# A third buffer for the router scores that ScalarE stores

**Trace summary.** The page is one execution under the profiler, slowest core; times in us unless marked ns, Lnnn a source line. Parts: engine busy times, 40 slices in busy tenths (PEclk is TensorE's granted clock), DMA queues, the critical chain, the costliest instruction groups (busy, mean ns, idle before and its releaser), DMA issues.

```text
span 4377.5 us, 41689 instructions
## 1 busy us (share of the span) xinstructions
PE 3971.2 (91%) x12950; PEld 2142.1 (49%) x12950; DVE 2958.2 (68%) x6616; ACT 1038.8 (24%) x2316; POOL 1533.4 (35%) x1524
## 2 busy tenths in 40 slices
PE   6999998899999988789885999999999999999993
PEld 1444446666655555556453444444444444444441
DVE  0111116733325897689477799999999989987788
ACT  0111112334411155577561011111111111111110
POOL 0000000100000015105116666566656666566563
PEclk8999998679999999899997999999999999999996
DMA  8111125612246349658568999999999999999996
GB/s 304 70 53 50 54 84 150 193 56 78 68 130 215 110 151 375 219 173 293 207 216 340 357 393 399 389 392 401 401 390 377 376 382 379 368 396 397 362 393 230
DMA packets 558252, 1134.97 MB, mean 259 GB/s; under 512 B 44364, under 2 KB 305996, under 8 KB 552928
## 3 DMA queue, kind: packets, MB, share of 16 engines
q0 software_dynamic: 187312, 680.61, 40.4%
q1 hardware_dynamic: 355768, 408.99, 27.8%
q10 hardware_dynamic: 14976, 43.00, 2.5%
HBM read 1048.12 MB, written 84.33 MB: 259 GB/s over the span
## 4 chain that ended last, share of the span: by engine, by line
PE 40%; DVE 21%; DMA 8%; issue 5%; ACT 2%; POOL 2%; SPq 0%; DVEq 0%; ACTq 0%; POOLq 0%
PE tl_ps L2065 11%; PE tl_ps L2081 10%; DVE tl_ps L2367 9%; DMA big<-in_peer_u 5%; PE tl_ps L1907 5%; PE tl_ps L1977 4%; DVE late L2359 3%; PE tl_ps L1925 2%; PE tl_ps L1950 2%; DMA late<-in_peer_u,ids 1%; PE tl_ps L2057 1%; POOL late L1808 1%; PE tl_ps L2029 1%; PE tl_ps L1881 1%; DMA s_sc<-tl_route_or_g 1%
## 5 line engine op out<-in xcount | busy, mean ns | idle before, releaser
L2081 PE MATMUL tl_ps<-big 128*128 128x512 f32 x2048 | 907.8, 597 | 23.2 <-POOL big L1820 17.1
L2065 PE MATMUL tl_ps<-big 128*128 128x512 f32 x2048 | 910.6, 598 | 0.0
L1808 POOL DMA_INDIRECT late<-in_peer_u,ids x538 | 556.6, 1035 | 847.8 <-DVE late L2359 675.9
L1808 POOL DMA_INDIRECT late<-in_peer_v,ids x516 | 512.2, 993 | 448.0 <-DVE tl_ps L2367 223.0
L2081 PEld LDWEIGHTS tl_ps<-big 128*128 128x128 f32 x2048 | 382.1, 192 | 460.6 <-issue 441.8
L2065 PEld LDWEIGHTS tl_ps<-big 128*128 128x128 f32 x2048 | 383.5, 192 | 435.7 <-issue 435.7
L2367 DVE SCALAR_TENSOR_TENSOR tl_ps<-late,big,tl_ps 128x1024 f32<-128x1024 f32 x410 | 527.8, 1287 | 36.5 <-issue 0.3
L2359 DVE SCALAR_TENSOR_TENSOR late<-late,tl_ps 128x1024 f32<-128x1024 f32 x410 | 478.1, 1216 | 6.5 <-DMA late<-in_peer_u,ids 5.6
L1907 PE MATMUL tl_ps<-big 128*128 128x384 f32 x1152 | 398.9, 497 | 7.3 <-ACT tl_route_or_g L2144 4.9
L2266 ACT COPY big<-tl_ps 128x512 f32<-128x512 f32 x256 | 149.4, 584 | 911.4 <-PE tl_ps L2057 910.9
L387 PE MATMUL pj_ps_z<-big,late 128*128 128x512 f32 (+1 forms) x864 | 352.0, 567 | 8.7 <-DMA big<-in_w_in 8.0
(11 more groups left out here) (336 smaller groups left out, 4712.3 us busy)
## 6 DMA issues: line engine op xcount, KB each, us to landing
big<-in_peer_u SPq DMA_DIRECT2D x128, 512.0 KB, 7.3
big<-in_peer_v SPq DMA_DIRECT2D x128, 512.0 KB, 9.3
big<-in_w_merge SPq DMA_DIRECT2D x72, 512.0 KB, 4.1
s_g<-late ACTq DMA_DIRECT2D x32, 1024.0 KB, 6.2
tl_route_or_g<-s_g SPq DMA_DIRECT2D x32, 1024.0 KB, 27.8
big<-in_w_peer_q SPq DMA_DIRECT2D x48, 512.0 KB, 5.2
big<-in_w_branch SPq DMA_DIRECT2D x72, 256.0 KB, 4.5
late<-in_w_ada SPq DMA_DIRECT2D x8, 2048.0 KB, 8.0
```

The lines of the kernel that those rows point to most:

```text
L1808: nc.gpsimd.indirect_dma_start(ring[slot_of[n]], None, table[0], bass.IndirectOffsetOnAxis(ap=keep.ids[:, at:at + 1], axis=0)).then_inc(ro ...
L2065: mm = nc.tensor.matmul(ps_a, utt[:, s % 2, k, :], h2t[:, k, :], start=(k == 0), stop=(k == DC - 1))
L2081: mm = nc.tensor.matmul(ps_o[v % 2][:, b, :], w[:, slot, i * P:(i + 1) * P], vch[:, slot, b * 512:(b + 1) * 512], start=(c == 0), stop=(c ...
```

**Starting point.**

| | before |
|---|---|
| median of 3 runs | 4381.17 us (4378.67 to 4384.57) |
| the profiled execution, its own time | 4379.11 us |
| the profiled execution, its span | 4377.5 us |
| PE, DVE, ACT, POOL busy, share of the span | 91%, 68%, 24%, 35% |
| first query stage with its surroundings, 1316 to 1420 us: PE, DVE, ACT busy | 99.72, 53.79, 17.22 us |
| second, 1700 to 1885 us | 149.78, 121.78, 107.38 us |
| third, 2150 to 2320 us | 134.84, 129.74, 89.14 us |
| last stage, 2320 to 4377 us | 1894.38, 1805.20, 225.17 us |

**Reference program.**

```python
def peer(x, w_q, keys, u_tab, v_tab):
    B, S, D = x.shape
    T = B * S
    xt = x.reshape(T, D)
    q = (xt @ w_q).reshape(T, PEER_HEADS, 2, PEER_DK // 2)
    s = jnp.einsum('thpd,hpkd->thpk', q, keys, preferred_element_type=jnp.float32)
    v1, i1 = lax.top_k(s[:, :, 0], PEER_TOPK)
    v2, i2 = lax.top_k(s[:, :, 1], PEER_TOPK)
    ...
    def blk(args):
        xi, ii, gi = args
        act = jax.nn.gelu(jnp.einsum('tkd,td->tk', u_tab[ii], xi, preferred_element_type=jnp.float32))
        return jnp.einsum('tk,tkd->td', (gi * act).astype(x.dtype), v_tab[ii])
```

**Change tried.** There are three score buffers instead of two. The third is placed in columns 768 to 1023 of an existing region of 1024 columns, behind other small tiles. Tile number o uses buffer o mod 3, its store counts on semaphore o mod 3, and ScalarE waits, before it writes a buffer, for the store three tiles back instead of two. The PSUM banks that the scores come from stay two. The number of gathered rows that are used before the last stage stays 142.

```diff
-        sc = route_or_g[:, 6 * D + 4 * GN:6 * D + 4 * GN + 2 * 2 * P].rearrange("p (s n) -> p s n", s=2)
+        sc = [route_or_g[:, 6 * D + 4 * GN + a * P:6 * D + 4 * GN + (a + 2) * P] for a in (0, 2)] + [keep.spare[:, 6 * P:8 * P]]
...
-        st_sc = [sem(f"tl_st_sc{k}") for k in range(2)]
+        st_sc = [sem(f"tl_st_sc{k}") for k in range(3)]
...
-                sp.wait_ge(st_sc[o % 2], 16 * (o // 2) + 16)
+                sp.wait_ge(st_sc[o % 3], 16 * (o // 3) + 16)
...
-            for k in range(2):
-                sp.wait_ge(st_sc[k], 16 * TILES * PH // 2)
+            for k in range(3):
+                sp.wait_ge(st_sc[k], 16 * TILES * PH // 3)
...
-                    if o >= 2:
-                        act.wait_ge(st_sc[o % 2], 16 * (o // 2))
-                    nc.scalar.copy(sc[:, o % 2, :], ps[:, 1 + 2 * (o % 2), 0:2 * P]).then_inc(sc_done, 1)
+                    if o >= 3:
+                        act.wait_ge(st_sc[o % 3], 16 * (o // 3))
+                    nc.scalar.copy(sc[o % 3], ps[:, 1 + 2 * (o % 2), 0:2 * P]).then_inc(sc_done, 1)
                     act.wait_ge(sc_done, o + 1)
-                    act.dma_start(T["sc"][t, h], sc[:, o % 2, :]).then_inc(st_sc[o % 2], 16)
+                    act.dma_start(T["sc"][t, h], sc[o % 3]).then_inc(st_sc[o % 3], 16)
```

**Estimate beforehand.** The prediction took the chain of waits as the bound, 31 us at most, with other engines close behind. Gains of 12, 6 and 2 us made 20 us, from 4381 to 4361 us, 8 times in 10 between 4347 and 4375 us.

**After the run.** New time over old: 0.9916, so faster.

| | before | after |
|---|---|---|
| median | 4382.47 us (4 runs, 4378.67 to 4384.57) | 4345.15 us (4 runs, 4341.19 to 4348.69) |
| ratio | | 0.9916 (95% interval 0.9898 to 0.9933) |
| the profiled execution, its span | 4377.5 us | 4346.4 us |
| PE, DVE, ACT, POOL busy, share of the span | 91%, 68%, 24%, 35% | 91%, 68%, 24%, 35% |

TensorE and VectorE run the same instructions in the same order; ScalarE's differ only in the buffer that a third of the score copies go to.

The account below looks back on a forecast made before the run.

Parts of the forecast that it names:

- the wait for the store goes away with a third buffer: ScalarE's score copies in the three query stages: 85.5 us over 27 waits go, except a little in each stage's last two heads.
- the 6 us for the second query stage: Gain forecast for the second query stage, where the store held 6.7% of 185 us, or 12.4 us, of the chain.
- 31 us at most: Upper limit for the second and third query stages, from the store's chain shares of 12.4 us and 19.0 us.
- The third stage, 12 us,: Third query stage: 1.5 us gained for each of 8 heads, where the store held 11.2% of 170 us, or 19.0 us.
- other engines are close behind: In a third-stage cycle, a 4.54 us wait yields about 1 us at once, as another engine's work ends soon after.
- the engine named, VectorE with its one-hot rows: Third query stage: TensorE also needs these rows, done at 2212.01 us, against 2212.97 us for ScalarE's one-hot columns.
- The first stage, 2 us,: First query stage: 2 us gained at its end, since ScalarE has little else to do and TensorE runs on.
- the dense stage simply starts earlier: Dense stage behind the query stages: does the same work and should only start earlier.
- the 50 us feared from two more waits for table loads: Dense stage, strongest contrary case: two more table loads like one of 24.97 us on the chain, giving 4411 us; slower overall 0.05.

**Why the prediction was wrong.**

The forecast was 4361 us, 20 us faster, at the least 4347 us; measured were 4345.15 us, 37 us faster.

- **That the wait for the store goes away with a third buffer** was right: 85.5 us of waiting became 8.3 us.
- **The main cause of the 37 us** is this wait in ScalarE's in-order stream, above all in the second of three query stages. With the wait put back everywhere the kernel took 4378.23 us, as before; with it put back in the second stage alone 4366.13 us, in the third alone 4353.18 us, against 4345.15 us without it.
- **The step that failed is the 6 us for the second query stage.** It measured 23.8 us between its first and last score copy, and 21.0 us by putting the wait back. The prediction took the store's share of the chain there, 6.7% or 12.4 us, as the most that could be won, and about half of that as its gain. But that share counts only the store itself. The chain gave to TensorE and to "issue" what the late columns brought about: gaps of 2.4 and 2.8 us ahead of two gate products in a cycle, and behind them matmuls at the lower clock (granted clock 0.50, 1.2 GHz), a query unit in 7.18 us instead of 5.33. From the third head to the end of that stage, the mean granted clock rose from 0.88 to 0.98 and TensorE's work fell from 73.54 to 63.79 us.
- **How much of it is the clock:** with the wait kept and the idle time filled with useless matmuls, that stretch shrank from 104.8 to 94.2 us, and without the wait to 80.2 us. So some 11 us are the clock and 14 us the idle time itself, an estimate from traces of single executions. The traces of the kernels before and after split the same stretch alike, into 9.75 us of TensorE's work and 14.75 us of its idle time. Whole-kernel times do not separate the run with fills from that without.
- **That the second and third stage together could give "31 us at most"**, the sum of the store's two shares of the chain (12.4 and 19.0 us), failed for the same reason: they gave 32.8 us (23.8 + 9.0). That this is so close to 31 is chance: the second stage gave nearly twice its share, the third less than half.
- **The third stage, 12 us,** was 9.0 us (8.0 by putting the wait back). That other engines are close behind was right, and the size somewhat high: 1.1 us for each head instead of 1.5. But the engine named, VectorE with its one-hot rows, hardly limits the stage now: TensorE's matmuls wait for those rows for 0.5 us in all, and TensorE itself is at work for 92.50 of 99.3 us, against 94.11 of 108.3 before. The clock's part there differs from trace to trace: TensorE's work in the stage was 94.11 us at a mean granted clock of 0.98 before, but 99.14 us at 0.94 with the wait put back in this stage alone and 98.08 us at 0.95 with it put back everywhere, against 92.50 us at 1.00 without the wait. **The first stage, 2 us,** was 1.5 us.
- **That the dense stage simply starts earlier** held: 2066.6 us before and 2063.8 us after, and 2062.6 and 2064.2 us with the wait put back in the second and the third stage alone. Of the 50 us feared from two more waits for table loads, 2 us came: behind the last score copy TensorE waited for table loads 10 times, 71.6 us, before and 12 times, 73.7 us, after.
- What stays open: the medians differ by 37 us, the profiled executions by 31 us, and putting all waits back costs 33 us. The interval of the ratio allows 29 to 45 us, so no stage is named for those 4 to 6 us.

The lower clock is told by the Trainium skill too: "TensorE: Matmul & The Clock Gate", section "HAM oscillation — how this bites in real kernels", describes matmul loops whose waits between tiles let the clock fall, so that the loss is paid again at every tile. The traces agree: a mean granted clock of 0.88 from the third head of the second stage on with the wait, and 1.00 with the wait and the gaps filled by 8 products.

**What to carry to other kernels.**

A wait's share of the chain is not an upper bound for what its removal brings (here 12.4 us of the chain, 23.8 us won). Look at what comes right behind it in the same cycle: if matmuls there are slower than the same matmuls elsewhere (7.18 us beside 5.33 us), the wait also costs clock, and that cost stands under TensorE's name. And where one engine's in-order stream serves two paths, a buffer too few on the harmless path (storing scores) delays the other (building columns).

**What the runs showed of the hardware.**

- In the kernel before, one query matmul took 486 ns at the median and up to 1008 ns; a gate product (eight matmul records) took 1.13 us at a granted clock of 1.00 and 2.05 us at 0.50. In the cycle shown, TensorE had been idle for 2.39 us, had worked for about 1.1 us and been idle again for 2.75 us before the slow ones; in the cycle shown of the kernel after, with one gap of 1.77 us, the query unit ran at 1.00.
- The clock fell behind a single gap too: with the wait put back in the second stage alone, TensorE worked for 5.33 us at 1.00, stood idle for 2.38 us, and the gate product behind took 2.05 us at 0.50 (1819.81 us). In the kernel after, a gate product behind a gap of 2.05 us took 1.13 us at 1.00 (1815.03 us).
- The third head of the second query stage started between 1786.74 and 1788.74 us in all seven traces, although the first head of that stage started anywhere from 1736.03 us (14 products as a fill) to 1743.40 us (the kernel after).
